# Moving the SBUF addresses of the weight ring and of TensorE's moving tiles in a four-layer decoder trunk

## The chip, the cores and the metric

One core of a Trainium2 chip runs the kernel. The metric is the device time of one execution in microseconds (us). Before the change three runs took 2304.13, 2313.67 and 2313.76 us; the median is 2313.67 us.

## What is computed

The reference is a decoder trunk over one sequence of 256 tokens with 2048 channels. Everything is float32 at the interface. Cut to what matters here:

```python
h = x
h = h + gmlp_chunk_mixer(rms_norm(h, a_ln), ...)     # gelu(h W_in), u * (W_s LN(v) + b), W_out
h = h + conv_ffn(rms_norm(h, ffn_ln[0]), ...)        # (silu(conv3(h W_g)) * (h W_u)) W_d
h = h + dilated_attention_mixer(rms_norm(h, b_ln), ...)   # 8 heads x 3 dilation groups, W_qkv, W_o
h = h + conv_ffn(rms_norm(h, ffn_ln[1]), ...)
return rms_norm(h, final_ln)
```

The hidden size of the feed-forward part is 5632. All weights together are 784 units of 128 x 1024 float32 numbers (512 KB each), read once.

## The kernel before, in words

**Activations** are kept transposed: 128 channels on the partitions, 256 tokens along the row, a block per 128 channels. A product needs float32 accuracy, and the kernel gets it from the fast float32r form of the matmul by splitting each number in a high and a low part. A moving tile therefore has rows of 512 numbers, 2048 bytes: 256 high parts, then 256 low parts. There are four such tensors: `X` (16 rows; the normed activations, line 143), `hid` (44 rows; the hidden layer, line 171), `GX` (16 rows; the gated product, line 176) and `OX` (8 rows; the heads' outputs, line 189).

**Weights** come through a ring of four slots. The SP queue loads one unit into `raw[slot]` (lines 320 to 333) when `lo_ready` says that the slot's unit of four units ago has been split. ScalarE writes the high parts to `w_hi[slot]` (`split_step`, line 435, after TensorE has finished the unit that was in the slot), VectorE subtracts and writes `w_lo[slot]` (line 724). Both run two units ahead of TensorE (`AHEAD = 2`).

**TensorE** works unit by unit in `multiply` (lines 1013 to 1024). A unit has eight 128 x 128 weight tiles, and each costs a pair of matmuls:

```python
nc.tensor.matmul(bank, hi, moving[:, kt, :], start=first, stop=False)                    # 1022: 512 columns
op = nc.tensor.matmul(bank[:, S:2 * S], lo, moving[:, kt, 0:S], start=False, stop=last)  # 1023: 256 columns
```

Each matmul is preceded by a load of its 128 x 128 weights (LDWEIGHTS), which runs beside the matmul before. So while TensorE streams a row of the moving tile it also reads a tile of `w_hi` or `w_lo`. There are 784 x 8 = 6272 pairs. In order of time and with the tensor that moves: V and U projections of the gMLP mixer (X, 512 pairs), its output product (GX, 256), gate and up of the first feed-forward part (X, 1408), its down product (hid, 1408), the heads' q, k and v (X, 8 x 144 = 1152, with small attention matmuls between them), the attention's output product (OX, 128; lines 1022/1023 and, for its first units, `out_part`, lines 1203/1204), gate and up of the second feed-forward part (X, 1408) and its down product (hid, 1408). The results are read from PSUM by ScalarE and VectorE, which write the next moving tensor (X: lines 455 and 740; GX: 609 and 859; hid: 514 and 781; OX: 660 and 959). GpSimd adds up squares and sums for the norms.

**Addresses.** Bytes are those within a partition. The program's first free byte is 16481, and a tile starts on the next multiple of 32, 16512, which is 128 past a multiple of 2048. The ring's tiles are 4096 bytes, `h` 16384 and X 32768, so all twelve ring tiles, `h` and X start 128 past a multiple of 2048: X stands at distance 0 from the ring by that measure. Behind X come the small tiles (`vecs` to `fin_rinv`), and then an area of 90112 bytes, the arena (lines 163 to 169), that starts at 133184, 64 past a multiple of 2048. The stages take turns in it: `hid`, `GX` and `OX` all start 64 past such a multiple, 64 bytes below the ring's offset. A weight tile starts a multiple of 512 bytes into its slot, and a row of a moving tile a multiple of 2048 bytes into its tensor.

Of the kernel before, what the change touches and what calls it, by code (L numbers as in the profile page):

```python
# [31 lines left out]
F32R = mybir.dt.float32r  # L32
BF16 = mybir.dt.bfloat16
ACT = mybir.ActivationFunctionType
ALU = mybir.AluOpType
AX_X = mybir.AxisListType.X

P = 128
S = 256
D = 2048  # L40
KT = D // P
FFN = 5632
FB = FFN // P
HEADS = 8
# [10 lines left out]
UT = 8  # L55
RING = 4
AHEAD = 2
UC = UT * P


# [43 lines left out]
def pair_of(j):  # L104

    return bass.ds(2 * j, 2)


def one(c):
    return bass.ds(c, 1)  # L110
# [18 lines left out]
def trunk(nc, w_stream, x_t, vecs_d, ws_t, bs_row, mask_d, rope_d, out):  # L129
    with ExitStack() as ctx:  # L130
        def sb(name, shape, dt=F32):
            return ctx.enter_context(nc.sbuf_tensor(name, shape, dt))
# [2 lines left out]
            return ctx.enter_context(nc.semaphore(name))  # L135


        raw = [sb(f"raw{i}", [P, UC]) for i in range(RING)]
        w_hi = [sb(f"w_hi{i}", [P, UC], F32R) for i in range(RING)]
        w_lo = [sb(f"w_lo{i}", [P, UC], F32R) for i in range(RING)]  # L140
        h = sb("h", [P, KT, S])
        x_at = nc.sbuf_base
        X = sb("X", [P, KT, 2 * S], F32R)
        vecs = sb("vecs", [P, VECS])
        rinv = sb("rinv", [P, S])
        std = sb("std", [P, S])
# [13 lines left out]
        fin_rinv = sb("fin_rinv", [P, 2])  # L160


        arena_at = -(-nc.sbuf_base // 32) * 32
        arena_bytes = FB * 2 * S * 4
        sb("arena", [P, FB * 2 * S])

        def place(name, at, shape, dt=F32):
            assert at + int(np.prod(shape[1:])) * 4 <= arena_bytes
            return nc.alloc_sbuf_tensor_at(name, shape, dt, offset=arena_at + at)

        hid = place("hid", 0, [P, FB, 2 * S], F32R)

        BLK = S * 4
        V = place("V", 0, [P, KT, S])
        U = place("U", KT * BLK, [P, KT, S])
        GX = place("GX", 2 * KT * BLK, [P, KT, 2 * S], F32R)
        at = 4 * KT * BLK
        WS = place("WS", at, [P, KT, P])
        BS = place("BS", at + 8 * BLK, [P, KT, P])
        at += 16 * BLK  # L180
# [5 lines left out]
        warm_r = place("warm_r", 2 * KT * BLK, [P, 2 * S], F32R)  # L186
        warm_b = place("warm_b", 2 * KT * BLK + 2 * BLK, [P, 2 * S], BF16)

        OX = place("OX", 0, [P, HEADS, 2 * S], F32R)
        at = HEADS * 2 * BLK  # L190
        QK = [place(f"QK{i}", at + i * 6 * BLK, [P, GROUPS, 2, S]) for i in range(2)]
        at += 12 * BLK
        VT = [place(f"VT{i}", at + i * 3 * BLK, [P, GROUPS, 2, P]) for i in range(2)]
# [114 lines left out]
        def vec(c):  # L308
            return vecs[:, c:c + 1]
# [117 lines left out]
        def _(act):  # L427
            def split_step(first, s, rounds=0):

                c = first + s + AHEAD  # L430
                slot, q = c % RING, rounds + c // RING
                act.wait_ge(raw_landed[slot], 16 * q + 16)

                wait_pos(act, units_done, RING * rounds + (c + 1 - RING))
                nc.scalar.activation(w_hi[slot][:, :], raw[slot][:, :], ACT.Copy).then_inc(hi_ready, 1)  # L435

            def settled():


                act.wait_ge(vecs_landed, 16)  # L440
# [9 lines left out]
            def norm_pair(n, pr):  # L450
# [3 lines left out]
                for b in range(2):  # L454
                    nc.scalar.activation(X[:, 2 * pr + b, 0:S], h[:, 2 * pr + b, :], ACT.Copy,  # L455
                                         scale=vecs[:, one(GAINS[n] + 2 * pr + b)]).then_inc(x_hi, 1)
# [59 lines left out]
            def ffn(layer, u0, p0, ud, pd):  # L516
# [7 lines left out]
                def down(i, s):  # L524
                    c = s // 11 - 1
                    if ud + 44 + s + AHEAD < UNITS or layer == 0 or i == 0:
                        split_step(ud, s, rounds=11 * i)
# [28 lines left out]
            for load, n in enumerate(X_LOADS):  # L556
# [3 lines left out]
                for _ in range(n):  # L560
                    nc.scalar.activation(X[:, b, 0:S], h[:, b, :], ACT.Copy, scale=vec(GAINS[0] + b)).then_inc(x_hi, 1)
                    b += 1
# [23 lines left out]
            for k in range(4, KT * KT // UT + 4):  # L586
# [19 lines left out]
                for jg in range(NORM_PAIRS):  # L606
                    if k == gx_step(jg):
                        act.wait_ge(gated, jg + 1)
                        nc.scalar.activation(GX[:, pair_of(jg), 0:S], U[:, pair_of(jg), :], ACT.Copy).then_inc(gx_hi, 1)

# [46 lines left out]
            def head_out(h_):  # L657
                act.wait_ge(attended, h_ + 1)
                settled()
                nc.scalar.activation(OX[:, h_, 0:S], out_ps, ACT.Copy).then_inc(o_hi, 1)  # L660

# [55 lines left out]
        def _(dve):  # L717
            def split_step(first, s, rounds=0):

                c = first + s + AHEAD  # L720
                slot = c % RING

                dve.wait_ge(hi_ready, RING * rounds + c + 1)
                nc.vector.tensor_tensor(w_lo[slot][:, :], raw[slot][:, :], w_hi[slot][:, :], ALU.subtract)\  # L724
                    .then_inc(lo_ready, 1)
# [11 lines left out]
            def x_low(n, pr):  # L737
                for b in range(2):
                    dve.wait_ge(x_hi, KT * n + 2 * pr + b + 1)
                    nc.vector.scalar_tensor_tensor(X[:, 2 * pr + b, S:2 * S], h[:, 2 * pr + b, :],  # L740
                                                   vecs[:, one(GAINS[n] + 2 * pr + b)], X[:, 2 * pr + b, 0:S],
                                                   ALU.mult, ALU.subtract).then_inc(x_ready, 1)
# [41 lines left out]
            def ffn(layer, u0, p0, ud, pd):  # L784
# [7 lines left out]
                def down(i, s):  # L792
                    c = s // 11 - 1
                    if ud + 44 + s + AHEAD < UNITS or layer == 0 or i == 0:
                        split_step(ud, s, rounds=11 * i)
# [61 lines left out]
            def gx_low(jg):  # L857
                dve.wait_ge(gx_hi, jg + 1)
                nc.vector.tensor_tensor(GX[:, pair_of(jg), S:2 * S], U[:, pair_of(jg), :],  # L859
                                        GX[:, pair_of(jg), 0:S], ALU.subtract).then_inc(gx_ready, 1)  # L860

# [95 lines left out]
            def head_out(h_):  # L957
                dve.wait_ge(o_hi, h_ + 1)
                nc.vector.tensor_tensor(OX[:, h_, S:2 * S], out_ps, OX[:, h_, 0:S], ALU.subtract)\
                    .then_inc(o_ready, 1)  # L960
# [51 lines left out]
        def _(pe):  # L1012
# [19 lines left out]
            def two_pairs(u, pair, moving, k_tiles, needs=None, after=None):  # L1032

                per = 2 * k_tiles // UT
                for n in range(2 * per):
                    if n % per == 0:

                        wait_pos(pe, pair_summed, pair + n // per - 1)
                    multiply(u + n, n % RING, tiles_of(n // per, moving, k_tiles, n % per),
                             needs if n < k_tiles // UT else None)  # L1040
                    if after:
                        after(n)
# [9 lines left out]
            def normed_ready(n):  # L1052
                return lambda kt: pe.wait_ge(x_ready, KT * n + kt + 1)

            def product(u0, p0, pairs, moving, k_tiles, needs, n=None, ms_at=3):


                two_pairs(u0, p0, moving, k_tiles, needs, (lambda k: mean_square(n) if k == ms_at else None)
                          if n is not None else None)
                per = 4 * k_tiles // UT  # L1060
                with pe.Fori(1, pairs // 2) as i:
                    two_pairs(u0 + per * i, p0 + 2 * i, moving, k_tiles)
# [17 lines left out]
            pe.wait_ge(ident_set, 1)  # L1080
            product(U_V, P_V, KT // 2, X, KT, normed_ready(0), 0, ms_at=5)

# [36 lines left out]

            product(U_AO, P_AO, KT // 2, GX, KT, gx_needed)  # L1120
            product(U_F0, P_F0, FB, X, KT, normed_ready(1), 1)
# [75 lines left out]
            def out_tiles(n, kts):  # L1197
                return [(acc[n // 2][:, n % 2, :], OX, kt, kt == 0, kt == HEADS - 1) for kt in kts]

# [23 lines left out]
            with pe.Fori(1, KT // 4) as i:  # L1223
                two_pairs(U_WO + 4 * i, P_WO + 2 * i, OX, HEADS)
            product(U_F1, P_F1, FB, X, KT, normed_ready(3), 3)
# [46 lines left out]
def stream(a_w_in, a_w_out, b_w_qkv, b_w_o, gate, up, down):  # L1272
# [9 lines left out]
    tiles = np.concatenate([p.reshape(-1, P, P) for p in parts])  # L1282
    return np.ascontiguousarray(tiles.reshape(UNITS, UT, P, P).transpose(0, 2, 1, 3)).reshape(UNITS, P, UC)

# [54 lines left out]
```

## Time and profile before

| | |
|---|---|
| median of three runs | 2313.67 us |
| lowest, highest | 2304.13, 2313.76 us |
| the profiled execution's own time | 2305.63 us |
| its span, first to last instruction | 2303.9 us |
| what lies around the span | 1.7 us |
| mean granted TensorE clock | 0.996 of full speed |

The profile is of one execution, and rows of it hold for that one alone. PE is TensorE's matmuls, PEld its weight loads, DVE VectorE, ACT ScalarE, POOL GpSimd, SP the queue that loads weights. Matmuls are pipelined: the end of one is modelled, and the next starts before it. The time that a matmul costs is therefore the distance from its start to the next start, and not its own duration.

### The profile page before, as it was taken

Reading aid. Unit: us, or ns where it says so; the run is one execution under the profiler, and the core shown is the slowest. Engines: PE = TensorE matmul, PEld = TensorE weight load, DVE = VectorE, ACT = ScalarE, POOL = GpSimd, SP = SyncE. Lnnn points to the kernel's source line nnn. Section 1 sums busy time; section 2 is a strip of 40 time slices with the busy share of each in tenths; the row PEclk is TensorE's granted clock in tenths of the full one; section 3 lists DMA queues with packets and bytes.
Section 4 is the critical chain, followed back from the end, with each engine's and each line's share of the span. In section 5 each row is a group of like instructions: output and inputs, shape, how many; then the busy total and the mean of one; then the engine's idle time right before and its main releaser. Section 6 shows DMA issues by size and latency. Waiting matters only on the chain.

```text
span 2303.9 us, 38095 instructions
## 1 busy us (share of the span) xinstructions
PE 2283.7 (99%) x13098; PEld 1992.9 (87%) x13098; DVE 1488.1 (65%) x1764; ACT 1273.1 (55%) x1587; POOL 104.5 (5%) x85
## 2 busy tenths in 40 slices
PE   8999999999999999999999999999999999999998
PEld 6888888888888888888888888888888888888887
DVE  6578666666666655556666666687776667654443
ACT  5455466666666644444555554556666666654443
POOL 3122100000000000000000000010000000000000
PEclk8999999999999999999999999999999999999999
DMA  6645555555555555555555555555556555555553
GB/s 234 197 158 164 188 183 185 182 187 186 187 186 183 190 184 187 187 181 199 167 171 164 171 168 171 165 160 193 186 191 190 190 187 190 187 190 188 184 187 131
DMA packets 115477, 419.21 MB, mean 182 GB/s; under 512 B 12832, under 2 KB 12960, under 8 KB 115168
## 3 DMA queue, kind: packets, MB, share of 16 engines
q1 hardware_dynamic: 114192, 413.43, 55.0%
q0 software_dynamic: 512, 2.95, 0.3%
q10 hardware_dynamic: 720, 2.10, 0.2%
q8 instruction: 37, 0.61, 0.1%
q14 instruction: 16, 0.13, 0.0%
HBM read 416.33 MB, written 2.10 MB: 182 GB/s over the span
## 4 chain that ended last, share of the span: by engine, by line
PE 96%; DVE 1%; POOL 1%; issue 1%; DMA 1%; ACT 0%; ACTq 0%; DVEq 0%; POOLq 0%
PE acc L1022 62%; PE acc L1023 31%; DVE X L740 1%; POOL vsum L398 1%; PE sc_ps L1160 0%; PE sc_ps L1140 0%; PE sc_ps L1147 0%; DMA h<-x_t 0%; PE acc L1203 0%; DMA raw<-w_stream 0%; PE sc_ps L1155 0%; PE sc_ps L1139 0%; PE misc L1131 0%; DVE w_lo L724 0%; ACT U L596 0%
## 5 line engine op out<-in xcount | busy, mean ns | idle before, releaser
L1022 PE MATMUL acc<-X,w_hi 128*128 128x512 f32 x4480 | 1583.5, 398 | 8.0 <-DVE X L740 6.8
L724 DVE TENSOR_TENSOR w_lo<-raw,w_hi 128x1024 fp32r<-128x1024 f32 x784 | 969.4, 1242 | 532.5 <-ACT w_hi L435 531.6
L1023 PE MATMUL acc<-X,w_lo 128*128 128x256 f32 x4480 | 1256.8, 281 | 0.0
L435 ACT ACTIVATE w_hi<-raw 128x1024 fp32r<-128x1024 f32 x784 | 825.4, 1058 | 474.6 <-PE acc L1023 467.2
L1022 PEld LDWEIGHTS acc<-X,w_hi 128*128 128x128 f32 x4480 | 842.0, 188 | 208.6 <-DVE X L740 6.5
L1023 PEld LDWEIGHTS acc<-X,w_lo 128*128 128x128 f32 x4480 | 847.8, 189 | 0.4
L1022 PE MATMUL acc<-hid,w_hi 128*128 128x512 f32 x1408 | 497.6, 397 | 0.0
L1023 PE MATMUL acc<-hid,w_lo 128*128 128x256 f32 x1408 | 395.7, 281 | 0.0
L1022 PEld LDWEIGHTS acc<-hid,w_hi 128*128 128x128 f32 x1408 | 264.7, 188 | 65.4
L1023 PEld LDWEIGHTS acc<-hid,w_lo 128*128 128x128 f32 x1408 | 264.3, 188 | 0.0
L445 ACT ACTIVATE hc<-acc 128x512 f32<-128x512 f32 x104 | 62.2, 598 | 160.0 <-PE acc L1023 160.0
L729 DVE TENSOR_TENSOR tsum<-hc,acc 128x512 f32<-128x512 f32 x104 | 71.5, 687 | 101.4 <-ACT hc L445 101.4
L363 POOL TENSOR_TENSOR ssum<-ssum,sq 128x512 f32<-128x512 f32 x24 | 33.1, 1380 | 1293.5 <-ACT sq L448 1293.5
L1022 PE MATMUL acc<-GX,w_hi 128*128 128x512 f32 x256 | 90.7, 398 | 0.8 <-DVE GX L859 0.8
L505 ACT ACTIVATE conv<-gu,vecs 128x256 f32<-128x256 f32 x88 | 53.0, 603 | 62.9 <-DVE gu L748 62.9
L748 DVE TENSOR_TENSOR gu<-tsum,rinv 128x512 f32<-128x512 f32 x104 | 72.4, 696 | 3.6
L1023 PE MATMUL acc<-GX,w_lo 128*128 128x256 f32 x256 | 71.9, 281 | 0.0
L628 ACT ACTIVATE hc<-acc 128x512 f32<-128x512 f32 (+1 forms) x40 | 22.2, 556 | 82.3 <-PE acc L1023 82.3
L455 ACT ACTIVATE X<-h,vecs x48 | 21.9, 503 | 73.9 <-DVE h L757 73.6
L1022 PEld LDWEIGHTS acc<-GX,w_hi 128*128 128x128 f32 x256 | 48.1, 188 | 13.0 <-DVE GX L859 1.1
L740 DVE SCALAR_TENSOR_TENSOR X<-h,vecs,X (+1 forms) x64 | 43.5, 708 | 23.4 <-ACT X L455 19.6
L435 ACT ACT_TABLE_LOAD x44 | 56.5, 1283 | 0.9
(141 smaller groups left out, 1081.8 us busy)
## 6 DMA issues: line engine op xcount, KB each, us to landing
raw<-w_stream SPq DMA_DIRECT2D x784, 512.0 KB, 3.6
out<-out_sb SPq DMA_DIRECT2D x8, 256.0 KB, 2.9
h<-x_t ACTq DMA_DIRECT2D x3, 512.0 KB, 7.1
WS<-ws_t POOLq DMA_DIRECT2D x1, 1024.0 KB, 7.5
BS<-bs_row POOLq DMA_DIRECT2D x1, 1024.0 KB, 10.6
mask<-mask_d POOLq DMA_DIRECT2D x1, 576.0 KB, 3.9
h<-x_t ACTq DMA_DIRECT2D x2, 256.0 KB, 4.8
rope<-rope_d POOLq DMA_DIRECT2D x1, 256.0 KB, 3.1
```

Source lines behind the costliest of these rows:

```text
L363: nc.gpsimd.tensor_tensor(ssum[:, :], ssum[:, :], sq[:, :, :].rearrange("p a b -> p (a b)"), ALU.add).then_inc(ss_added, 1)
L398: nc.gpsimd.tensor_tensor(vsum[:, :, :], vsum[:, :, :], U[:, 12 + 2 * k:14 + 2 * k, :], ALU.add)\
L435: nc.scalar.activation(w_hi[slot][:, :], raw[slot][:, :], ACT.Copy).then_inc(hi_ready, 1)
L445: nc.scalar.activation(hc[:, :, :], acc[s][:, :, 0:S], ACT.Copy).then_inc(hcopied, 1)
L505: nc.scalar.activation(conv[:, :], gu[:, 0, 2:S + 2], ACT.Identity, bias=vecs[:, one(cv + 3 * FB + j)], scale=vecs[:, one(cv + 2 * FB + j) ...
L628: nc.scalar.activation(hc[:, 0:n, :], acc[(par + m) % 2][:, 0:n, 0:S], ACT.Copy).then_inc(hcopied, 1)
L724: nc.vector.tensor_tensor(w_lo[slot][:, :], raw[slot][:, :], w_hi[slot][:, :], ALU.subtract)\
L729: nc.vector.tensor_tensor(tsum[:, :, :], hc[:, :, :], acc[s][:, :, S:2 * S], ALU.add)\
L740: nc.vector.scalar_tensor_tensor(X[:, 2 * pr + b, S:2 * S], h[:, 2 * pr + b, :], vecs[:, one(GAINS[n] + 2 * pr + b)], X[:, 2 * pr + b, 0:S ...
L748: nc.vector.tensor_tensor(gu[:, :, 2:S + 2], tsum[:, :, :], over(rinv, 2), ALU.mult)\
L1022: nc.tensor.matmul(bank, hi, moving[:, kt, :], start=first, stop=False)
L1023: op = nc.tensor.matmul(bank[:, S:2 * S], lo, moving[:, kt, 0:S], start=False, stop=last)
```

## The change

It moves tiles in SBUF; no instruction is added, removed or reordered. Filler tiles put the ring, `h` and the arena on a multiple of 2048 bytes and X 256 bytes past one; the arena now stands ahead of the small tiles, 512 bytes larger, and `hid`, `GX` and `OX` begin 128, 64 and 192 bytes past a multiple of 2048. The tiles that share the arena behind `GX` and `OX` move up by 512 bytes. Distances from the ring's offset: X 0 to +256, hid -64 to +128, GX -64 to +64, OX -64 to +192.

```diff
+X_SHIFT, HID_SHIFT, GX_SHIFT, OX_SHIFT = 256, 128, 64, 192
+SHIFTS = 512
...
+        row = 2 * S * 4
+        sb("lead", [P, (-(-(-nc.sbuf_base // 64) * 64) % row) // 4])
+
         raw = [sb(f"raw{i}", [P, UC]) for i in range(RING)]
         w_hi = [sb(f"w_hi{i}", [P, UC], F32R) for i in range(RING)]
         w_lo = [sb(f"w_lo{i}", [P, UC], F32R) for i in range(RING)]
         h = sb("h", [P, KT, S])
+        sb("x_lead", [P, X_SHIFT // 4])
         x_at = nc.sbuf_base
         X = sb("X", [P, KT, 2 * S], F32R)
+        sb("arena_lead", [P, (-nc.sbuf_base % row) // 4])
+        arena_at = nc.sbuf_base
+        arena_bytes = FB * 2 * S * 4 + SHIFTS
+        sb("arena", [P, arena_bytes // 4])
+        assert x_at % row == X_SHIFT and arena_at % row == 0
+
         vecs = sb("vecs", [P, VECS])
...
-        arena_at = -(-nc.sbuf_base // 32) * 32
-        arena_bytes = FB * 2 * S * 4
-        sb("arena", [P, FB * 2 * S])
-
...
-        hid = place("hid", 0, [P, FB, 2 * S], F32R)
+        hid = place("hid", HID_SHIFT, [P, FB, 2 * S], F32R)
...
-        GX = place("GX", 2 * KT * BLK, [P, KT, 2 * S], F32R)
-        at = 4 * KT * BLK
+        GX = place("GX", 2 * KT * BLK + GX_SHIFT, [P, KT, 2 * S], F32R)
+        at = 4 * KT * BLK + SHIFTS
...
-        OX = place("OX", 0, [P, HEADS, 2 * S], F32R)
-        at = HEADS * 2 * BLK
+        OX = place("OX", OX_SHIFT, [P, HEADS, 2 * S], F32R)
+        at = HEADS * 2 * BLK + SHIFTS
```

## Rows read from the trace of the kernel before

**Rows 1.** The page: busy time by engine, and the slices.
```profile
span 2303.9 us, 38095 instructions
PE 2283.7 (99%) x13098; PEld 1992.9 (87%) x13098; DVE 1488.1 (65%) x1764; ACT 1273.1 (55%) x1587; POOL 104.5 (5%) x85
...
PEclk8999999999999999999999999999999999999999
```

**Rows 2.** The page: the chain that ended last, by engine, and HBM traffic.
```profile
HBM read 416.33 MB, written 2.10 MB: 182 GB/s over the span
...
PE 96%; DVE 1%; POOL 1%; issue 1%; DMA 1%; ACT 0%; ACTq 0%; DVEq 0%; POOLq 0%
```

**Rows 3.** The page: costliest groups, the two splits, and X's low part.
```profile
L724 DVE TENSOR_TENSOR w_lo<-raw,w_hi 128x1024 fp32r<-128x1024 f32 x784 | 969.4, 1242 | 532.5 <-ACT w_hi L435 531.6
...
L435 ACT ACTIVATE w_hi<-raw 128x1024 fp32r<-128x1024 f32 x784 | 825.4, 1058 | 474.6 <-PE acc L1023 467.2
```

**Rows 4.** Groups by form, 1600 to 2030 us (gate and up, second layer).
```profile
L1022 PE MATMUL acc<-X,w_hi 128*128 128x512 f32 x1242 | 430.6, 391 | 0.0
L1023 PE MATMUL acc<-X,w_lo 128*128 128x256 f32 x1241 | 347.5, 280 | 0.0
```

**Rows 5.** Groups by form, 325 to 800 us (gate and up, first layer).
```profile
L1022 PE MATMUL acc<-X,w_hi 128*128 128x512 f32 x1345 | 475.3, 399 | 0.0
```

**Rows 6.** Groups by form, 810 to 1050 us (down product, first layer).
```profile
L1022 PE MATMUL acc<-hid,w_hi 128*128 128x512 f32 x680 | 240.3, 397 | 0.0
```

**Rows 7.** Groups by form, 45 to 115 us (V projection).
```profile
L1022 PE MATMUL acc<-X,w_hi 128*128 128x512 f32 x203 | 70.4, 394 | 0.0
```

**Rows 8.** Groups by form, 230 to 300 us (gMLP output product).
```profile
L1022 PE MATMUL acc<-GX,w_hi 128*128 128x512 f32 x199 | 70.4, 397 | 0.0
```

**Rows 9.** Groups by form, two windows of the heads: 1126.9 to 1152, 1158.8 to 1162.9 us.
```profile
L1022 PE MATMUL acc<-X,w_hi 128*128 128x512 f32 x73 | 25.8, 399 | 0.0
...
L1022 PE MATMUL acc<-X,w_hi 128*128 128x512 f32 x13 | 4.6, 393 | 0.0
```

**Rows 10.** Timeline of PE from 29.2 us: start, us, what.
```profile
29.20 0.63 PE L1022 MATMUL acc<-X,w_hi 128*128 128x512 f32 x1
29.63 0.41 PE L1023 MATMUL acc<-X,w_lo 128*128 128x256 f32 x1
29.84 0.63 PE L1022 MATMUL acc<-X,w_hi 128*128 128x512 f32 x1
30.27 0.41 PE L1023 MATMUL acc<-X,w_lo 128*128 128x256 f32 x1
30.48 0.63 PE L1022 MATMUL acc<-X,w_hi 128*128 128x512 f32 x1
```

**Rows 11.** Line 1022 in two windows: us, busy (x), clock, DMA share, GB/s.
```profile
29.20:31.00 1.80, 1.77 (x3) 0.50 0.72 209
1699.00:1702.00 3.00, 3.00 (x10) 1.00 0.60 212
```

**Rows 12.** Timeline of PE from 1699.9 us (X, second layer).
```profile
1699.91 0.39 PE L1022 MATMUL acc<-X,w_hi 128*128 128x512 f32 x1
1700.14 0.28 PE L1023 MATMUL acc<-X,w_lo 128*128 128x256 f32 x1
1700.26 0.39 PE L1022 MATMUL acc<-X,w_hi 128*128 128x512 f32 x1
```

**Rows 13.** Timeline of PEld from 2099.9 us: weight loads beside the matmuls.
```profile
2099.87 0.19 PEld L1022 LDWEIGHTS acc<-hid,w_hi 128*128 128x128 f32 x1
2099.99 0.19 PEld L1023 LDWEIGHTS acc<-hid,w_lo 128*128 128x128 f32 x1
2100.22 0.19 PEld L1022 LDWEIGHTS acc<-hid,w_hi 128*128 128x128 f32 x1
```

**Rows 14.** Timeline of PE from 9.15 us: warm-up matmuls in bf16, merged.
```profile
9.15 1.47 PE L1078 MATMUL acc<-warm_b 128*128 128x512 bf16 x6
```

**Rows 15.** Groups by form, whole span: one of the same warm-up matmuls.
```profile
L1078 PE MATMUL acc<-warm_b 128*128 128x512 bf16 x6 | 1.5, 381 | 0.0
```

**Rows 16.** Groups by form, whole span: VectorE's two forms of line 740.
```profile
L740 DVE SCALAR_TENSOR_TENSOR X<-h,vecs,X x48 | 31.8, 678 | 19.8 <-ACT X L455 19.6
...
L740 DVE SCALAR_TENSOR_TENSOR X<-h,vecs,X 128x256 fp32r<-128x256 f32 x16 | 11.7, 799 | 3.6 <-ACT X L561 3.6
```

## The prediction

> **What bounds the kernel now.** The page comes first. TensorE's matmuls cover 99% of the span, its weight loads 87%, at full clock in nearly every slice [rows 1], and the chain that ended last is TensorE for 96% [rows 2]. The next in line have room: VectorE's w_lo split waits 532 us for ScalarE, and ScalarE's w_hi split waits 467 us for TensorE [rows 3]. So only the distance from one pair of matmuls to the next counts, times 6272 pairs.
>
> That distance comes from the groups by form. A 512-column matmul has not ended when the next one of its line begins, so a group's busy time over its count is the distance of two pairs. It is 430.6 / 1242 = 346.7 ns in the second gate and up [rows 4], 475.3 / 1345 = 353.4 in the first [rows 5], 240.3 / 680 = 353.4 in the down product [rows 6], 346.8 for V [rows 7], about 353.7 for GX [rows 8]. There are two levels, 6.7 ns apart, and the engine is never idle at either. A matmul's own duration tells them apart: 391 or 394 ns at the short level, 397 to 399 at the long one. The heads, restarted after each insertion of attention work, show both: 399 in one window, 393 in another [rows 9].
>
> Three things about these levels matter. X stands at one address throughout and has both levels, so X's old distance does not fix the level. The tensors 64 bytes below the ring's offset (hid, GX) show the long level alone in the rows read. And there is something to win: at half clock a pair takes 640 ns, from 29.20 to 29.84 and to 30.48 [rows 10]; the granted clock there is the lower of its two levels, 1.2 GHz [rows 11], and 768 columns at that are 640 ns with nothing over. At 2.4 GHz, the level of all steady stretches, the same columns would be 320 ns, and 346.7 or 353.4 are taken. The excess, 27 to 33 ns a pair, exists at full clock only, is spread over both matmuls (230 ns for 512 columns, 120 for 256 [rows 12]) and comes beside a weight load that starts with each matmul [rows 13]. The bf16 warm-up matmuls, with half the bytes, take (1.47 - 0.38) / 5 = 0.218 us per 512 columns [rows 14, 15]. So the excess looks like one of reading four-byte numbers at full speed, perhaps against the other reader; that is what an address could change.
>
> **The change part by part.** No instruction is added or removed, so no queue (SP's, POOL's, ScalarE's) is passed or lengthened; filler tiles cost nothing. What moves is addresses, and each is priced by the level that its pairs take. All sums are against the profiled execution, 2305.6 us.
>
> *X, 0 to +256.* It feeds 4480 pairs. I take the short level in the steady stages, since X reaches it already and the new place is as far from the ring's offset as a distance in 512 bytes can be; weight tiles lie multiples of 512 apart, so this holds for all eight of a unit. The first gate and up gains 1408 x 6.7 = 9.4 us. V, U and the second gate and up are taken as short already: 0. For the heads' 1152 pairs I count 0, since the restarts stay; bound 1152 x 6.7 = 7.7 us of gain. From the other side, if X took the long level throughout, the second gate and up, V and U would lose (1408 + 512) x 6.7 = 12.9 us.
>
> *hid, -64 to +128.* It leaves the distance at which only the long level was read: 2 x 704 x 6.7 = 9.4 us of gain, other end 0 (it stays).
>
> *GX and OX, -64 to +64 and +192.* 256 and 128 pairs: 1.7 and 0.9 us of gain, other end 0.
>
> *The splits, evacuations and loads.* Their tiles change address as well. In the steady stages the idle times above cover them: a w_lo split of 1242 ns [rows 3] against eight pairs, 2774 ns at the short level. Without cover they stand only at the start, where X's low parts are written one by one: the two forms of that line differ by 121 ns [rows 16], so 16 of them bound the cost at 1.9 us either way; I take 0. The weights' transfer stays hidden: HBM is read at 182 GB/s over the span [rows 2], and the pairs' gain is about 1%, so it is asked for 184.
>
> Sum: 9.4 + 9.4 + 1.7 + 0.9 = 21.4 us, to 2284.2. The median shown is 2313.7, 8.1 above the profiled execution. If the second gate and up were at the long level in the two slower runs, that would be 9.4 us, so the pairs may account for this as well: the medians would then differ by 29.5 us, of which 8 are a matter of the draw in the kernel before.
>
> **A rule against the change.** The rows show a level that differs with the tensor read. The Trainium skill, in "SBUF — State Buffer", section "Who interferes with whom", says that TensorE has two read ports of its own, one for the moving operand and one for weights, and never waits for anyone. By that an address would be free of cost and the sum would be 0. The trace agrees in part only: no idle time between pairs, but an excess that half clock doesn't have. "TensorE: Matmul & The Clock Gate", section "Back-to-back issue gap", gives N / 2.4 + 2.5 ns per matmul, so some 325 ns a pair; as an estimate from that page the whole kernel would come to about 2140 us.
>
> **The rivals.**
>
> *The levels stay a draw (40%).* What picks the level is how the two streams happen to fall when a stage starts, and an offset of a multiple of 64 bytes doesn't touch it. For: X has both levels at one address; an uninterrupted stage of 475 us never leaves its level. Against: hid and GX, one long. The time is between all of hid, GX, OX and F-stages as profiled, 2305.6, and the median's 2313.7, up to 2318.5 with everything long; centre 2310. That nothing is changed, as in the rule above, gives the same.
>
> *A third, longer level (15%), slower.* The place is the 256 bytes of X: if the streams collide more often there, each of X's 4480 pairs takes one step more than the long level, 360.1 ns, while the other tensors stay at 353.4. Against the profile that is 12.9 for X's short stages going long and 4480 x 6.7 = 30.0 for the step: 2348.5. It decides only if X loses more than the first 12.9: 2325.2 is reached at 1.5 ns above the long level per pair of X. For: nothing excludes a gap of 360. Against: no steady stretch of the rows read has it.
>
> *The excess goes (7%).* If the streams no longer disturb each other at all, a pair takes what the bf16 rows give, 218 + 109 = 327 ns. Against the 346.7 of the sum above that is 6272 x 19.7 = 124 us more of gain, to 2160. One step down, to 340, would be 42 us, to 2242.
>
> **How the numbers follow.** My forecast (38%) is the short level in all steady stages: 2284. A difference under 0.5% (11.6 us) can hardly be told from none in this kernel, the more as its own runs lie 9.6 us apart. Faster by more than that, below 2302.1, is the forecast and the vanished excess, 0.38 + 0.07 = 0.45. Slower, above 2325.2, is the third level, 0.15. Same is the draw, 0.40. The forecast's own range is 2274 (heads short as well, start 2 us better) to 2302 (only one of the two large stages gains). The draw's cases reach 2318.5, and with the 1.9 us at the start 2320. Together 2272 to 2321 holds 78 in 100; a few of the slower cases end near 2325, so I put the high end at 2323.
>
> **What would show it.** Right: every steady 100 us of gate and up and of down holds 288 matmuls of line 1022 instead of 283, their mean duration is 391 to 394 ns for hid too, and the chain is still TensorE. The heads may show both. Draw: the first gate and up or hid again 397 to 399, and repeated runs some 9 us apart. Third level: over 400 ns in X's windows, 277 in 100 us. Wrong in another way: a wait of line 1022 for w_lo, which would mean that the splits had become slower, or PEclk under 9 in a steady slice.

## The result, and the profile after

Twenty runs each: 2302.2 us in the median after the change (2291.73 to 2311.56) against 2305.72 before (2304.13 to 2314.86). The ratio is 0.9972, with a 95% interval of 0.9960 to 0.9984: a gain of 0.28% that is clear of noise and under the 0.5% that counted as a change. The medians lie 3.5 us apart, the means 7.2 (2308.6 and 2301.4). The forecast was 2284.

The runs say more than their median. Before, 12 lie at 2304.1 to 2306.3 and 8 at 2313.2 to 2314.9. After, 5 lie at 2291.7 to 2294.0, 12 at 2301.4 to 2303.4 and 3 at 2310.8 to 2311.6. The steps between the groups are about 9 us (8.9 to 9.2), and 1408 pairs x 6.7 ns are 9.4: by that size a step is one gate and up stage at the other level. This is read from the groups and from the stages of single profiles; no run of the slower or faster groups of these two kernels was profiled. How often a group comes is not fixed either: of 25 more runs of the kernel before, taken beside e5, e8 and e11, 3 were in the slower group (0 of 7, 3 of 11, 0 of 7) and none near 2295. So part of the 0.28% depends on the share of 8 in 20 drawn here. (The description before the prediction gives 1408 pairs to each down product. It is 704 each, 1408 together, as the profile counts and the prediction's working had it.)

The profiled execution took 2303 us. Its page, busy time by engine:

```profile
span 2301.2 us, 38095 instructions
PE 2281.5 (99%) x13098; PEld 1990.8 (87%) x13098; DVE 1488.1 (65%) x1764; ACT 1272.9 (55%) x1587; POOL 104.4 (5%) x85
```

Nothing else is new in kind: VectorE's 1488.1 us are the same to the tenth [rows 1], and the 512-column matmuls stand on line 1032 now. Groups by form of the kernel after, busy us and mean ns behind the bar. In this order: X from 45 to 115 us (V), GX from 230 to 300, X from 325 to 790 (first gate and up), hid from 810 to 1040, OX from 1510 to 1540, X from 1600 to 2030 (second gate and up):

```profile
L1032 PE MATMUL acc<-X,w_hi 128*128 128x512 f32 x199 | 70.4, 399 | 0.0
...
L1032 PE MATMUL acc<-GX,w_hi 128*128 128x512 f32 x199 | 70.4, 396 | 0.0
...
L1032 PE MATMUL acc<-X,w_hi 128*128 128x512 f32 x1342 | 465.3, 394 | 0.0
...
L1032 PE MATMUL acc<-hid,w_hi 128*128 128x512 f32 x657 | 230.7, 393 | 0.0
...
L1032 PE MATMUL acc<-OX,w_hi 128*128 128x512 f32 x86 | 30.4, 397 | 0.0
...
L1032 PE MATMUL acc<-X,w_hi 128*128 128x512 f32 x1218 | 430.4, 399 | 0.0
```

Busy time over count again gives the distance of two pairs: V 353.8 ns (346.8 in [rows 7]), first gate and up 346.7 (353.4 in [rows 5]), second gate and up 353.4 (346.7 in [rows 4]), hid 351.1 (353.4 in [rows 6]), GX and OX 353.8 and 353.5. In short windows this quotient is up to 0.5 ns too high, because a matmul cut by the window's edge adds busy time; by the starts of the matmuls V, GX and OX are all at 353.3, the long level. So X still has both levels, only in other stages, and the one lasting gain is hid's: 1408 x 2.2 = 3.1 us.

### The profile page after: what moved, and what is told of

Same layout as the page of the kernel before. It is cut to its first block, busy times and chain, and to the rows that moved or that the text cites. A ratio compares the mean times of both kernels' runs of the same rounds, so it can differ in the third digit from the quotient of the medians.

```text
span 2301.2 us, 38095 instructions
## 1 busy us (share of the span) xinstructions
PE 2281.5 (99%) x13098; PEld 1990.8 (87%) x13098; DVE 1488.1 (65%) x1764; ACT 1272.9 (55%) x1587; POOL 104.4 (5%) x85
## 4 chain that ended last, share of the span: by engine, by line
PE 96%; DVE 1%; POOL 1%; issue 1%; ACT 0%; DMA 0%; ACTq 0%; DVEq 0%; POOLq 0%
PE acc L1032 62%; PE acc L1033 31%; DVE X L750 1%; POOL vsum L408 1%; PE sc_ps L1170 0%; PE sc_ps L1150 0%; PE sc_ps L1157 0%; DMA h<-x_t 0%; PE acc L1213 0%; PE sc_ps L1165 0%; PE sc_ps L1149 0%; PE misc L1141 0%; DMA raw<-w_stream 0%; DVE w_lo L734 0%; ACT U L606 0%
```

## The experiments

A kernel's profile shows four tensors in stages of their own, so one run tries four distances. "Distance" is a moving tensor's place less the ring's. e1 to e4, e6, e7 and e10 ran once each.

**e1: hid alone.** The kernel before with `hid = place("hid", 192, ...)`, which is 128 above the ring's offset modulo 256, and 192 bytes more arena.

> Only hid moves, from 64 below the ring's offset to 128 above it; everything else keeps its old place. Distance theory (the level follows how far the moving row starts from the weight tile, modulo some hundred bytes): both down products go from 353.4 to about 350.9 ns a pair, 3.5 us less together, and nothing else changes: first gate and up 353.4, second 346.7 or 353.4, so 2301 or 2311 us. Rival, absolute address (hid here starts 256 past a multiple of 512, in the changed kernel 128 past one): the down products show another level than 350.9. Rival, pure draw at a stage's start: 353.4 or 346.7.

2303.25 us. hid from 810 to 1050 us:

```profile
L1022 PE MATMUL acc<-hid,w_hi 128*128 128x512 f32 x684 | 240.2, 393 | 0.0
```

351.1 ns, the distance theory's number, and at another absolute address than in the changed kernel.

**e2: everything at distance 0.** From here on all edits but e12's are against the changed kernel.

```diff
-X_SHIFT, HID_SHIFT, GX_SHIFT, OX_SHIFT = 256, 128, 64, 192
+RING_SHIFT, X_SHIFT, HID_SHIFT, GX_SHIFT, OX_SHIFT = 0, 0, 0, 0, 0
```

`RING_SHIFT` is the ring's own place past a multiple of 2048; it is 0 unless said.

> Ring, X, hid, GX and OX all on a multiple of 2048, distance 0 for all four. Distance theory: hid, GX and OX now behave as X did before, so each stage of them is either at 346.7 or at 353.4 with uneven single distances, and no stage shows 350.9; total between 2285 and 2316 us by the draws. Rival, absolute address: as all addresses differ from those of X before (128 past), nothing ties hid to X's two levels. Rival, the tensor itself matters (44 rows against 16): hid stays at one level of its own whatever its place.

2315.05 us, with hid at 353.4 ns and a mean duration of 399 ns, the sign of X's long level (hid at its old place had 397 [rows 6]):

```profile
L1030 PE MATMUL acc<-hid,w_hi 128*128 128x512 f32 x680 | 240.3, 399 | 0.0
```

So hid's long level has X's duration now; that hid can have the short level at this distance too is seen in e5 and e7.

**e3: all addresses 64 higher, distances kept.** Ring 64, X 320, hid 192, GX 128, OX 256.

> All distances as in the changed kernel, but ring, X, hid, GX and OX all moved up by 64 bytes. Distance theory: stage by stage the same levels as in the changed kernel: hid 350.9 in both down products, GX and OX 353.4, X 346.7 or 353.4; 2292, 2302 or 2311 us. Absolute address: hid (192 past a multiple of 512, where OX was) goes to 353.4, GX (128 past) to 350.9.

2304.16 us. hid from 810 to 1040 us, then GX from 230 to 300:

```profile
L1032 PE MATMUL acc<-hid,w_hi 128*128 128x512 f32 x656 | 230.4, 393 | 0.0
...
L1032 PE MATMUL acc<-GX,w_hi 128*128 128x512 f32 x199 | 70.4, 396 | 0.0
```

351.2 and 353.8 ns, each with the mean duration of the changed kernel: absolute address falls as an explanation. X again had its first gate and up at the short level and its second at the long one.

**e4: the places exchanged.** X 128, hid 256, GX 192, OX 384.

> Ring at 0; X at +128, hid at +256, GX at +192, OX at +384. Distance theory: X takes 350.9 ns in both gate and up stages, without a draw, and hid draws between 346.7 and 353.4 as X did at +256. Then total about 2306 less 7 to plus 7 us. Rival, the tensor matters and not the distance: X keeps drawing between 346.7 and 353.4, and hid stays at 350.9. Rival, one more level: some stage above 354 ns, which would be the slower case of the prediction in small.

2307.38 us. X in the first gate and up (325 to 795 us), then hid (810 to 1045):

```profile
L1032 PE MATMUL acc<-X,w_hi 128*128 128x512 f32 x1339 | 470.2, 393 | 0.0
...
L1032 PE MATMUL acc<-hid,w_hi 128*128 128x512 f32 x666 | 235.4, 399 | 0.0
```

X has hid's 351.1 now, in both stages and in the heads, and hid X's 353.4 with 399. OX at +384 takes 28.5 / 81, or about 352 (351.0 by the starts), again as +128 does. In e7 hid stands at +256 as well, and there it is at the short level, 346.7 (970 to 1205 us):

```profile
L1039 PE MATMUL acc<-hid,w_hi 128*128 128x512 f32 x679 | 235.4, 391 | 0.0
```

So +256 has the two levels of distance 0. The distance counts modulo 256, and the tensor doesn't count.

**e5: choosing the level by a restart.** e2 with this in `product`, where `after` calls it behind the mean square (three units in the gate and up stages, one in V):

```diff
+            def restart():
+                for n in range(2):
+                    nc.tensor.transpose(sc_ps[:, 0, P * n:P * (n + 1)], ident[:, :], ident[:, :])
```

> All four tensors at distance 0, and in the V stage and both gate and up stages two 128-column transposes of the identity into an unused bank, three units after the mean square. Theory: at distance 0 the level is set by how the two readings fall after the last interruption; in the heads a stretch after two such transposes was at 346.7 every time, after the attend matmuls at 353.3 every time. So V and both gate and up stages take 346.7, and the down products, which follow without an interruption and at the same distance, keep it: about 2305 less 9.4 less 9.4 less some 2 us, 2284, in every run alike. Rival, the level is drawn anew at random at each interruption: the stages show 346.7 or 353.3, runs spread over 2284 to 2316. Rival, what follows the transposes in the heads is not what follows them here: both stages at 353.3, 2313 to 2316.

Six runs: 2284.19, 2284.63, 2285.32, 2285.59, and 2301.36, 2303.36; ratio to the kernel before 0.9913 (0.9896 to 0.9930). The profiled run was of the slower two. Its first gate and up (345 to 800 us), first down product (810 to 1050) and second gate and up (1600 to 2030):

```profile
L1030 PE MATMUL acc<-X,w_hi 128*128 128x512 f32 x1289 | 455.5, 399 | 0.0
...
L1030 PE MATMUL acc<-hid,w_hi 128*128 128x512 f32 x680 | 240.3, 399 | 0.0
...
L1030 PE MATMUL acc<-X,w_hi 128*128 128x512 f32 x1242 | 430.6, 391 | 0.0
```

353.4, 353.4 and 346.7. In the first gate and up the 22 pairs ahead of the transposes (321.7 to 329.4 us) were at 346.7, and all behind them at 353.4: the transposes, which took 0.14 us (one pair's distance is 489 ns there), changed the level. The same two transposes were followed by the long level in one stage and the short in the other, and each down product kept the level of the stage that ran into it without an interruption (the second one was at 346.7 too). An interruption thus re-sets the level, but these transposes don't choose it reliably. The expectation of every run alike was a miss. The four faster runs weren't profiled, so which of their stages were short is not shown. The kernel before shows the same without any edit: V was at 353 up to 39.7 us, at 346.7 behind the mean square's matmul, and at 353.3 from 125.3 us, behind the next small matmul.

**e6: distances between the multiples of 64.** X 32, hid 96, GX 160, OX 224.

> Distances that are no multiples of 64: X +32, hid +96, GX +160, OX +224. Distance theory with a period of 256 bytes: X and OX lie between known places (0 draws, 64 and 192 give 353.3, 128 gives 351.1), hid and GX beside 128. If the granule is 64 bytes, +32 behaves as 0 (drawing) and +96 as 64 or 128; if it is finer, new levels appear. Draw only: everything at 346.7 or 353.3. A level under 346.7 would be the shorter one that the prediction gave 7%.

2284.15 us. X in the first gate and up (325 to 790 us), X inside a head (1116.5 to 1140), hid (810 to 1035), GX (230 to 300):

```profile
L1032 PE MATMUL acc<-X,w_hi 128*128 128x512 f32 x1343 | 465.6, 390 | 0.0
...
L1032 PE MATMUL acc<-X,w_hi 128*128 128x512 f32 x68 | 23.6, 390 | 0.0
...
L1032 PE MATMUL acc<-hid,w_hi 128*128 128x512 f32 x644 | 225.4, 393 | 0.0
...
L1032 PE MATMUL acc<-GX,w_hi 128*128 128x512 f32 x204 | 70.8, 392 | 0.0
```

346.7 for X in all its stages with a duration of 390 ns that neither of its old levels had, the heads included, where it had always been mixed; 350.0 for hid, 346.7 for GX; OX, at +224, took 353.3 by its starts (OX had 353.3 at -64 too). The granule is 32 bytes or finer.

**e7: columns or loads?** X at 128. In the first gate and up the w_lo matmul takes all 512 columns, which adds the product of the two low parts that the reference's precision does not need; in the second the 512-column matmul is split:

```diff
+                    if mode[0] == 2:
+                        nc.tensor.matmul(bank[:, 0:S], hi, moving[:, kt, 0:S], start=first, stop=False)
+                        nc.tensor.matmul(bank[:, S:2 * S], hi, moving[:, kt, S:2 * S], start=False, stop=False)
...
+                    if mode[0] == 1:
+                        op = nc.tensor.matmul(bank, lo, moving[:, kt, :], start=False, stop=last)
```

> X at +128 (351.1 ns a pair in both gate and up stages, of which 320 are columns at 2.4 GHz). First gate and up: the low weights' matmul takes 512 columns in place of 256 (adds the low times low product, which the kernel leaves out). Second: the 512-column matmul is cut in two of 256, each with its own weight load. If the excess is one of columns read (4 bytes each), the first stage takes 351.1 x 1024 / 768 = 468 ns a pair and the second about 354; if it is one of weight loads running beside a matmul, 427 + 31 = 458 for the first and 320 + 47 = 367 for the second. If the two together decide, between.

Line 1041 counts 1179 matmuls in the 550 us from 350 on, and the three lines of the split 1194 each in the 430 us from 1720 on:

```profile
L1041 PE MATMUL acc<-X,w_lo 128*128 128x512 f32 x1179 | 462.2, 392 | 0.0
...
L1036 PE MATMUL acc<-X,w_hi 128*128 128x256 f32 x1194 | 339.4, 284 | 0.0
```

466.5 ns a pair speaks for columns (468 expected, 458 for loads). 360.1 ns for the split lies midway between 354 and 367. Neither alone explains both: over the bare columns the excess is 31 ns in the pair, 40 in the longer pair, 40 in the split one.

**e8: everything at +32.** `X_SHIFT, HID_SHIFT, GX_SHIFT, OX_SHIFT = 32, 32, 32, 32`.

> Ring on a multiple of 2048, all four moving tensors 32 bytes past one. Distance theory: what X showed at +32 (346.7 ns a pair in every stage, the heads too) holds for hid, GX and OX; against the kernel with X +32, hid +96, GX +160, OX +224 (2284.2 us) that takes 2816 x 3.3 = 9.4 us off the down products and 0.9 off OX: 2274 us, and all runs within 2 us, as nothing is drawn. Rival, the tensor matters (44 rows of hid): the down products stay at 350 or 351, 2284 us. Rival, X's 346.7 everywhere was a lucky draw of one run: runs spread over 10 us or more.

2281.09 us in the median of six (2279.25 to 2281.98), ratio 0.9883 (0.9862 to 0.9905). X (325 to 790 us), hid (810 to 1035), GX (230 to 300), OX (1500 to 1528), X (1600 to 2010):

```profile
L1032 PE MATMUL acc<-X,w_hi 128*128 128x512 f32 x1342 | 465.3, 390 | 0.0
...
L1032 PE MATMUL acc<-hid,w_hi 128*128 128x512 f32 x650 | 225.4, 390 | 0.0
...
L1032 PE MATMUL acc<-GX,w_hi 128*128 128x512 f32 x203 | 70.4, 390 | 0.0
...
L1032 PE MATMUL acc<-OX,w_hi 128*128 128x512 f32 x81 | 28.1, 390 | 0.0
...
L1032 PE MATMUL acc<-X,w_hi 128*128 128x512 f32 x1184 | 410.5, 390 | 0.0
```

346.7 to 346.9 throughout, one duration, and runs within 2.7 us of each other. The expected 2274 (in e9 too) rests on a wrong count: the down products have 1408 pairs and not 2816, so they are worth 4.7 us and not 9.4, and the sum is 2278.6. Some 2 us are still missing, and they are at the start of the second gate and up. A faster OX stage ends sooner, X's low parts don't, and behind the longer wait (2.08 us; 1.37 in e6) TensorE runs at the lower clock for a stretch (timeline from 1535.5 us; then the windows 1530.7:1536, 1536:1540 and 1540:1544 with busy us, count and granted clock):

```profile
1535.52 0.28 PE L1033 MATMUL acc<-X,w_lo 128*128 128x256 f32 x1
1537.87 0.61 PE L1032 MATMUL acc<-X,w_hi 128*128 128x512 f32 x1 [2.08 <-DVE X L750]
1538.28 0.41 PE L1033 MATMUL acc<-X,w_lo 128*128 128x256 f32 x1
```

```profile
1530.70:1536.00 5.30, 5.10 (x30) 1.00 0.59 198
1536.00:1540.00 4.00, 2.13 (x7) 0.77 0.73 255
1540.00:1544.00 4.00, 4.00 (x20) 0.81 0.65 215
```

The wait alone doesn't bring the lower clock. e12 has as long a wait at this place, and its profiled run, at 2279.82 us, stayed at the full clock (timeline, then the last two of the windows):

```profile
1538.02 0.50 PE L1024 MATMUL acc<-X,w_hi 128*128 128x512 f32 x1 [2.10 <-DVE X L742]
```

```profile
1536.00:1540.00 4.00, 1.98 (x11) 1.00 0.75 225
1540.00:1544.00 4.00, 4.00 (x25) 1.00 0.79 235
```

**e9: everything at +160.**

> The same with +160, where GX alone was seen, at 346.7 in its one stage of 256 pairs. Distance theory: 346.7 in all stages, 2274 us, all runs alike. Rival, GX's level was a draw as at distance 0: stages at 346.7 and 353.3 side by side and runs 9.4 us apart.

2281.55 us, four runs within 0.15 us, again above the expected 2274; hid at 225.7 / 651 = 346.7, X 465.6 / 1343 = 346.7. GX's level in e6 was no draw.

**e10: the place of w_lo alone.** X 160, hid 32, GX 96, OX 224 from w_hi, and

```diff
+        sb("lo_lead", [P, 64 // 4])
         w_lo = [sb(f"w_lo{i}", [P, UC], F32R) for i in range(RING)]
```

> The low weights' tiles alone moved up by 64 bytes, so each tensor has two distances: X +160 to w_hi and +96 to w_lo, hid +32 and -32, GX +96 and +32, OX +224 and +160. If the load beside the 512-column matmul (that of w_lo) decides, X shows 350.0, hid 353.3, GX 346.7, OX 346.7; if the load beside the 256-column one (w_hi) decides, 346.7, 346.7, 350.0, 353.3; if loads have no part and only the moving tile's own place counts (ring unmoved), the second list as well. Levels outside both lists mean that the two add up.

2310.15 us. X (325 to 800 us), hid (810 to 1045), GX (230 to 300), OX (1505 to 1548):

```profile
L1033 PE MATMUL acc<-X,w_hi 128*128 128x512 f32 x1345 | 475.3, 397 | 0.0
...
L1033 PE MATMUL acc<-hid,w_hi 128*128 128x512 f32 x674 | 235.2, 393 | 0.0
...
L1033 PE MATMUL acc<-GX,w_hi 128*128 128x512 f32 x203 | 70.4, 391 | 0.0
...
L1033 PE MATMUL acc<-OX,w_hi 128*128 128x512 f32 x96 | 33.6, 394 | 0.0
```

353.4, 349.0, 346.8, 350.0. X, which w_hi and the moving tile leave where e9 had it at 346.7, lost 6.7 ns when the tiles of w_lo moved. One rival is that the writes into the moved tiles disturb TensorE, and not its own reads of them. The trace speaks against it: in the first gate and up, 426 distances that lie wholly inside a VectorE write of `w_lo` have a mean of 353.3 ns, and 580 that touch none have 353.3 as well. `h` moved by 64 bytes too, but TensorE doesn't read it, and distances with VectorE idle throughout are at 353.3 too. So the weight loads have a part in the excess. Neither list came true, only GX fits the first; which of the two loads decides can't be said, and that they add up is not shown.

**e11: the changed kernel with X at +32.** `X_SHIFT = 32`, the rest 128, 64 and 192.

> The changed kernel with one number other: X at +32 in place of +256. Distance theory: X takes 346.7 ns a pair in V, U, both gate and up stages and the heads, in every run; hid stays at 351.1, GX and OX at 353.3. Against the profile of X +32 with hid +96 (2284.2 us) the down products cost 1408 x 1.1 = 1.5 us and GX 256 x 6.7 = 1.7 us more: 2287 us, runs within 2 us of each other and not 2292, 2302 and 2311. Rival, the other tensors' places or the draw rule X as well: runs some 9.4 us apart as in the changed kernel.

2287.69 us, four runs from 2285.91 to 2288.14, ratio 0.9924 (0.9907 to 0.9940). X is at 465.6 / 1343 = 346.7 and 410.5 / 1184 = 346.7, and the three groups of runs are gone. One thing was not expected, GX (230 to 300 us):

```profile
L1032 PE MATMUL acc<-GX,w_hi 128*128 128x512 f32 x202 | 70.5, 393 | 0.0
```

349.0 ns at +64, where the changed kernel and e3 had 353.3 (by the starts). So +64 also has more than one level.

**e12: +32 in the layout of before.**

```diff
+        sb("x_lead", [P, 8])
         x_at = nc.sbuf_base
...
-        arena_at = -(-nc.sbuf_base // 32) * 32
+        arena_at = nc.sbuf_base + (160 - nc.sbuf_base) % 256
         arena_bytes = FB * 2 * S * 4
+        sb("arena_lead", [P, 64])
```

> The layout of before (ring 128 past a multiple of 2048, arena behind the small tiles), with two fillers alone: X 32 bytes and hid, GX and OX 32 bytes above the ring's offset modulo 256. Distance theory: as the kernel with everything at +32, 2281 us and all runs within 2 us, 346.7 ns a pair in all stages. Rival, the alignment of the ring to 2048 or the place of the small tiles has a part: another level, or a stage at 350 and more.

2281.53 us, four runs from 2279.82 to 2281.91, ratio 0.9897 (0.9880 to 0.9913); X 465.3 / 1342 and hid 225.4 / 650, 346.7 and 346.8. Neither the multiple of 2048 nor the order of the tiles has a part.

All runs but e10 and the two kernels together, ns from one pair to the next (by the starts, unaltered stages alone):

```
distance mod 256     0              32     64            96     128    160    192    224
level                346.7 / 353.3  346.7  353.3 / 348.9 350.0  351.1  346.7  353.3  353.3
seen in              X, hid, OX;    all 4  GX            hid    hid, X all 4  all      OX
                     GX 353.3 alone                             OX            but X
```

(At 192, which is 64 below the ring, stand hid, GX and OX before; GX had it in e4, OX after the change.)

## Why the prediction was wrong

**The bound** was read rightly. Only the distance of the pairs moved the time, TensorE stayed at 99%, and VectorE and ScalarE kept their busy times.

**The step that failed** is the one on X: "I take the short level in the steady stages, since X reaches it already and the new place is as far from the ring's offset as a distance in 512 bytes can be". The period is 256 bytes (e4), and so +256 is distance 0, where X had been. X went on having two levels by the stage and by the run, so the short level was not to be had for certain in any stage. In the profiled execution the first gate and up did gain its 9.4 us, and the second, which the prediction took as short already and put at 0, lost as much (346.7 to 353.4); V, at 0 too, went long as well, 256 x 6.7 = 1.7 us. The times suggest that the change let the first stage draw: none of the 20 runs before is at 2295, nor of the 25 more, and five after are near 2293. Why it never came out short before is open.

**hid: a size.** 9.4 us were taken, from 353.4 to 346.7. Its new distance has a level of its own, 351.1, and gave 3.1 us (in e1 by itself). The rows before had only two levels, and I let them stand for all.

**GX and OX:** 2.6 us taken, none came; both stayed at the long level in the profiled run.

**The heads** were counted at 0, and that held, since distance 0 remained.

**The rivals.** The draw (40%) came nearest, and the guess beside the sum, that the two slower runs before had the second gate and up at the long level, fits the twenty runs. But it said that a multiple of 64 bytes doesn't touch the level, and hid refutes that; its centre of 2310 leaned on three runs of which two were of the slower group. The third, longer level was not seen in any steady stage. That the excess goes was not seen either: the least was 346.7.

**The rule weighed.** By the rows on X in e9 and e10 (346.7 and 353.4) the address of the weights costs 6.7 ns a pair. The Trainium skill, "SBUF — State Buffer", section "Who interferes with whom", has TensorE's two read ports wait for no one; here the measurement decides against it, at least for float32r at full clock. That its sum of 0 was off by only 0.28% is owed to the distances that this change picked.

**The range**, 2272 to 2323, held the time. The sign was right; the size, 21.4 us from the profiled execution, was six times the 3.5 us between the medians and three times the 7.2 between the means.

## What to carry to other kernels

Where a stream of float32r matmuls at full clock is the bound, try the place of the moving tile against that of the weights in steps of 32 bytes: in this kernel 32 or 160 took 24 us (1.0% of the median), for 32 at the cost of one filler tile of 32 bytes and one of 256 (e12), and the 14 runs of e8, e9 and e12 show no steps of 9 us. When runs fall in groups, divide the step by the number of like instructions in a stage before averaging. And let one profile test several values, when stages use different tensors.

## What was not expected of the hardware

- At the half clock a pair takes 640 ns with no excess [rows 10, 11]; at full clock at least 346.7 for columns worth 320. The least excess, 26.7 ns, remained at every distance tried; its cause stays open. e7's longer pair ties it more to columns than to loads, its split pair to neither, and e10 shows that the weights' place shifts it.
- The levels are 346.7, 348.9, 350.0, 351.1 and 353.3, that is 1/3, 1/2, 2/3 and all of 6.7 ns above the lowest. They are means, and equal means need not be the same thing. By the starts of line 1022 in the kernel before, hid at -64 goes 353, 353, 354 ns throughout, while X at its long level repeats 350, 350, 361 (from 499.69 us: 500.04, 500.40, 500.75, 501.10, 501.46). At +128 (e1) distances near 346 and near 354 are mixed.
- At distance 0 the level holds for 1374 pairs behind the last interruption, and in e5 over into the next product at the same distance; an interruption of 0.14 us was enough to change it. What in the interruption sets it is open.
- A wait of 2.08 us in e8 was followed by the lower clock for some microseconds, one of 2.10 us in e12 was not; in the changed kernel the same place, with a wait of 1.31 us at 1549.08 us, stayed at a granted clock of 1.00. e12's profiled run took 2279.8 us and its other three 2281.4 to 2281.9; that they had the slower stretch is likely from the 1.7 us and not shown.
